# Gate modulation tiles early in the second stage, and a halo band over 128 rows

**Profile.** How to read it: one execution, slowest core, us unless ns; L and a number is a source line. 1 busy time by engine, 2 the same in 40 slices (tenths; PEclk the granted TensorE clock), 3 DMA queues, 4 the chain that set the end, 5 groups by cost and what they waited for, 6 DMA issues and landing times.

```text
span 516.4 us, 4354 instructions; the slowest of 8 cores (499.2 to 516.4 us)
## 1 busy us (share of the span) xinstructions
PE 411.8 (80%) x1644; PEld 325.6 (63%) x1644; DVE 392.4 (76%) x366; ACT 235.6 (46%) x237; POOL 9.4 (2%) x11
## 2 busy tenths in 40 slices
PE   3046596586577799999999999998999777979780
PEld 3035474465455577778888878886786665758460
DVE  1367798697598759878878636899978879978656
ACT  3222313313312365577665514775866744754230
POOL 0000000000000000000000000031000000000000
PEclk9658889787977788888888859999999899997976
DMA  8999999999999999999999847999999999999922
GB/s 233 298 320 350 341 323 310 343 348 328 338 339 315 347 339 345 343 338 340 336 309 317 259 150 258 322 352 337 343 352 343 327 326 343 347 343 328 289 108 81
DMA packets 24692, 160.25 MB, mean 310 GB/s; under 512 B 3008, under 2 KB 3136, under 8 KB 6368
## 3 DMA queue, kind: packets, MB, share of 16 engines
q1 hardware_dynamic: 23760, 157.42, 90.5%
q10 hardware_dynamic: 912, 2.56, 1.9%
HBM read 158.92 MB, written 1.05 MB: 310 GB/s over the span
## 4 chain that ended last, share of the span: by engine, by line
PE 48%; DMA 30%; DVE 15%; ACT 3%; issue 1%; SPq 1%; DVEq 0%; ACTq 0%
DMA raw<-w_mod 17%; PE ps L739 14%; PE ps L740 13%; PE ps L741 13%; DVE lo L523 8%; DMA raw<-w_out 6%; DMA raw<-w_up 6%; DVE raw L514 5%; ACT hi L361 3%; PE ps L744 2%; PE ps L810 2%; PE ps L828 2%; SPq L305 1%; PE ps L841 1%; PE ps L840 1%
## 5 line engine op out<-in xcount | busy, mean ns | idle before, releaser
L523 DVE TENSOR_TENSOR lo<-raw,hi 128x2048 fp32r<-128x2048 f32 (+2 forms) x104 | 226.1, 2185 | 62.7 <-ACT hi L361 62.4
L361 ACT CAST hi<-raw 128x2048 fp32r<-128x2048 f32 (+2 forms) x104 | 187.2, 1807 | 102.4 <-PE ps L741 41.8
L739 PE MATMUL ps<-hi,u_own 128*128 128x512 f32 x328 | 149.2, 455 | 73.8 <-DVE lo L523 73.4
L514 DVE CUSTOM_DVE_ANT_0 raw<-raw,c,columns_sb 128x2048 f32<-128x2048 f32 x48 | 112.6, 2347 | 41.4 <-DMA raw<-w_mod 41.3
L740 PE MATMUL ps<-lo,u_own 128*128 128x512 f32 x328 | 143.2, 436 | 0.0
L741 PE MATMUL ps<-hi,u_own 128*128 128x512 f32 x328 | 142.6, 435 | 0.0
L739 PEld LDWEIGHTS ps<-hi,u_own 128*128 128x128 f32 x328 | 71.3, 217 | 100.6 <-DVE lo L523 74.3
L741 PEld LDWEIGHTS ps<-hi,u_own 128*128 128x128 f32 x328 | 71.4, 218 | 16.1
L740 PEld LDWEIGHTS ps<-lo,u_own 128*128 128x128 f32 x328 | 71.8, 219 | 13.9 <-issue 0.2
L378 ACT CAST u_halo<-u_raw 128x128 fp32r<-128x128 f32 x16 | 4.8, 299 | 112.8 <-DVE u_raw L544 112.8
L739 PE MATMUL ps<-hi,y_t 128*128 128x512 f32 x64 | 26.6, 416 | 10.1 <-DVE lo L523 10.0
(11 more groups left out here) (91 smaller groups left out, 233.9 us busy)
## 6 DMA issues: line engine op xcount, KB each, us to landing
raw<-w_in SPq DMA_DIRECT2D x68, 1024.0 KB, 12.7
raw<-w_mod SPq DMA_DIRECT2D x48, 1024.0 KB, 12.0
raw<-w_up SPq DMA_DIRECT2D x16, 1024.0 KB, 16.4
raw<-w_out SPq DMA_DIRECT2D x10, 1024.0 KB, 17.0
raw<-w_out SPq DMA_DIRECT2D x8, 512.0 KB, 17.1
x_in<-xt ACTq DMA_DIRECT2D x4, 512.0 KB, 10.3
raw<-w_out SPq DMA_DIRECT2D x8, 256.0 KB, 15.9
arena<-w_grp SPq DMA_DIRECT2D x1, 1024.0 KB, 13.6
```

Of the source, the lines that this page charges most:

```text
L361: nc.scalar.copy(hi[:, m % HI, cols], raw[:, s, cols]).then_inc(w_hi, 1)
L514: nc.vector.tensor_tensor_reduce(out=tile, in0=tile, in1=c2[:], scale=0.5, scalar=bias[:, n:n + 1], op0=ALU.mult, op1=ALU.add, accum_out=m ...
L523: nc.vector.tensor_tensor(lo[:, s, cols], raw[:, s, cols], hi[:, m % HI, cols].bitcast(F32), ALU.subtract).then_inc(w_lo, 1)
L739: nc.tensor.matmul(ps[:, bank], a_hi, w_hi_part, start=first, stop=False)
```

**Old kernel.**

- time, median of 3: 515.51 us
- lowest and highest: 515.47, 522.31 us
- span of the profiled execution (core 7): 516.4 us
- spans of cores 0 to 6: 506.4, 499.2, 512.5, 508.7, 501.9, 504.7, 512.8 us
- mean granted clock, cores 1, 4, 5: 0.903 to 0.906
- mean granted clock, cores 2, 3, 6, 7: 0.853 to 0.855
- TensorE matmul, VectorE, ScalarE busy: 80%, 76%, 46% of the span
- moved: 160.25 MB, mean 310 GB/s
- L514, a modulation tile on VectorE: 48 times, 2347 ns
- L523, low part of a weight tile on VectorE: 104 times, 2185 ns

**Computes.**

```python
def _layer(x, c, w_ada, b_ada, w_in, ...):
    mod = jax.nn.silu(c) @ w_ada + b_ada
    shift, scale, gate = jnp.split(mod, 3, axis=-1)
    u = x * (1 + scale[:, None, :]) + shift[:, None, :]
    h = u @ w_in
    p_in, p_gate, q, k, v, a_gate, g_merge = jnp.split(...)
    y_pool = _pool_mixer(p_in, w_pool_grp, pool_scale) * jax.nn.silu(p_gate)
    y_attn = _sliding_window_attention(q, k, v, sinks) * jax.nn.silu(a_gate)
    g_pool, g_attn = jnp.split(jax.nn.sigmoid(g_merge), N_BRANCHES, axis=-1)
    merged = g_pool * (y_pool @ w_pool_up) + g_attn * (y_attn @ w_attn_up)
    out = merged @ w_out
    return _layernorm(DEEPNORM_ALPHA * x + gate[:, None, :] * out, ln_g, ln_b)
```

**Change tried.** The 16 gate tiles all stand behind tiles 3 to 36 of the second stage, where seven of them stood before; the last gate row is turned ahead of tile 62 and no longer ahead of tile 79. The halo part of the pooling band is held for all 128 halo rows and no longer for the last 32 alone (the further rows are zero in the band), so it is loaded with 256 KB for 64 KB and its product runs over 128 rows.

```diff
-GATE_AFTER = (2, 7, 12, 17, 22, 27, 32, 38, 44, 49, 53, 57, 60, 69, 73, 76)
+GATE_AFTER = (3, 5, 8, 10, 13, 15, 17, 19, 21, 23, 25, 27, 29, 31, 33, 36)
...
-AT_GATE = (53, 55, 60, 79)
+AT_GATE = (53, 55, 60, 62)
...
-            act.dma_start(band_halo[P - 32:], band_in).then_inc(band_landed, 16)
+            act.dma_start(band_halo[:], band_in).then_inc(band_landed, 16)
...
                     nc.tensor.matmul(dst, pool_in[:, 1, chunk], band[:, g], start=True, stop=False)
-                    ins = nc.tensor.matmul(dst, pool_in[P - 32:, 0, chunk], band_halo[P - 32:, g * T:(g + 1) * T],
-                                           start=False, stop=True)
+                    ins = nc.tensor.matmul(dst, pool_in[:, 0, chunk], band_halo[:, g * T:(g + 1) * T], start=False,
+                                           stop=True)
...
-            np.ascontiguousarray(band[T - 32:T].reshape(32, -1)))
+            np.ascontiguousarray(band[:T].reshape(T, -1)))
```

**After the run.** Faster: a run takes 0.84% less time than it did.

The changed kernel took 512.25 us (median of 13 executions) beside 515.79 us for the kernel before; the ratio is 0.9916, with a 95% interval of 0.989 to 0.9941. In a second comparison, made later, it was 0.9882 (0.9856 to 0.9909). The change makes the kernel faster by about 1% (0.8% and 1.2% in the two comparisons), where 2.0% was forecast. Some executions of every kernel here are a few per cent longer, with a lower clock on one half of the chip, and the ratios leave these out while the medians hold them, so that a ratio can differ from the quotient of the two medians beside it. The profiled execution of the changed kernel has a span of 511.6 us.

What follows compares the result with a forecast made beforehand. Transfers through a ring of eight weight slots and TensorE were taken to set the pace in turn. From 515.5 us: - 13.6 (lost transfers) - 0.5 (gate turn) + 0.6 (halo band) + 2.5 (given back) = about 505 us, range 496 to 517.

Steps and rivals of the forecast that it cites:

- The transfers fall to shares of 0.92 and 0.74 between 260 and 340 us: Second stage, slowest core: TensorE busy without a gap at clock 0.81 to 0.85, costing 13.6 us of transfer time.
- a forecast of 140: Tile 3 to tile 34 after the change: 31 weight and 15 gate tiles, 46 x 3.05 = 140 us, 135 before.
- TensorE is the limit from about 160 us on: Second stage of the slowest core: TensorE, not the transfers, sets the pace from there; transfers are full again from 340 us.
- Its products take as many columns as before: Larger halo band of the pooling: 0.6 us more transfer, with no more columns for its products.
- 13.6 us of lost transfer time: Slowest core, second stage, 260 to 340 us: 40 x 0.08 + 40 x 0.26, subtracted whole from 515.5 us.
- 3.05 us for 1 MB at 340 to 346 GB/s: Pace of tile transfers through the ring, against 2.6 us a tile on TensorE at full clock in the late stretch.
- some 13 us can be gained: Behind tile 34: 24 us less to transfer, some 13 us of it gainable with TensorE at 2.6 us a tile.
- 2 to 3 us given back where late tiles become TensorE bound: Late tiles of the second stage: some time lost again to TensorE, entered in the sum as +2.5 us.
- The rival, a late stretch at a clock of 0.8 and 520 us: Late, denser stretch: 45 tiles lose 10 us or more, the starved second stage another 8; chance of slower 0.09.

**Why the forecast had the sign right and the size wrong.**

The forecast was 505 us for 515.5 us, 10.5 us faster; measured was 4.3 us (ratio 0.9916) and in a second comparison 6.0 us (0.9882), so the size was off by about a factor of two. The forecast rested on moving nine gate tiles (modulation tiles, which VectorE reduces without TensorE) to a stretch in which the transfers waited for TensorE.

**The main cause of what was measured.** In the kernel before, the 16 pooling products of a core alternated between 128 rows (its own) and 32 (the halo) and took 6.7 to 9.2 us for 3.7, and behind or within them every core had a time at half clock (the lower of the two levels, 1.2 GHz for 2.4): over the 20 us from the first halo product on the granted clock was 0.66 to 0.91 on the eight cores, and the DMA share 0.53 to 0.83, with a mean of 0.66. That is 6.8 us of transfer time lost for each core in the mean, of the 8.8 us that the eight cores lost in the mean between 260 and 340 us; TensorE was busy in all of these 20 us, and a weight tile keeps its slot of the ring until TensorE has used it. Either part of the change removes it. With the band over 128 rows alone the ratio was 0.9902: the stumble itself is gone, with a clock of 1.00 and a DMA share of 0.97 to 1.00 in those 20 us. With the gate tiles alone it was 0.9899: the stumble stays (clock 0.74 or 0.91), but there is work for the transfers that needs no TensorE, and the share was 0.93. Both together gave 0.9882 in the same comparison as the band alone, with intervals that overlap. The runs don't part the 0.19 us for each change of rows from the half clock, nor, within the gate tiles' part, the new places from the earlier turn of the last gate row.

**The transfers fall to shares of 0.92 and 0.74 between 260 and 340 us, and the change fills them.** Right: the share became 0.99 and 1.00. The time from tile 3 to tile 34 was 139 us for a forecast of 140, in part by luck: at the measured 336 GB/s the 46 tiles of 1 MB take 144 us, and only 46.7 MB or 45 tiles moved in these 139 us.

**TensorE is the limit from about 160 us on.** Too early. On the same core of the same execution the transfers were full from 160 to 260 us, and TensorE had 7.7 us of idle time, even at a clock of 0.79:

```profile
160.00:260.00 100.00, 92.31 (x355) 73.48 (x354) 79.83 (x91) 56.41 (x69) 0.00 (x0) 0.79 1.00 339
```

The loss began behind 260 us, and most of it with the pooling products.

**"Its products take as many columns as before", so the halo band only costs 0.6 us.** Wrong, and the step that missed the mechanism. The columns are the same; the rows are not, and each change of rows cost 0.19 us at full clock, with half clock on top; the band over 128 rows alone made the kernel faster by 1.0%. In the forecast all of the lost transfer time was laid to the amount of TensorE's work in the second stage; 9.4 of the 13.6 us lay in the 20 us from the first halo product on.

**13.6 us of lost transfer time, taken as the gain of the kernel.** This term was mis-sized, and it is the step that made the size wrong. It was read from core 7, whose clock was 0.81 for some 130 us up to the products. Not every core or execution has that: cores 0, 1, 4 and 5 of the same execution kept a higher clock and lost 3.4 to 7 us in the 20 us of the products (shares of 0.65, 0.73, 0.83, 0.83), and in the 23 executions of the kernel before behind the ratios of the two later comparisons, the slowest core's mean clock was 0.89 or more, for 0.854 here. In the first comparison it may be common: of the 11 executions of the changed kernel behind its ratio, 8 have at least two cores with a mean clock of 0.85 to 0.87, and for the kernel before the clocks of one execution alone are known. The mean loss of the four cores with the higher clock is 4.8 us, near the gains of 4.3 and 6.0 us; that this is the size that holds from one execution to the next is an estimate from one trace.

**3.05 us for 1 MB at 340 to 346 GB/s, so that some 13 us can be gained.** Off by 2%, against the gain. With all eight cores at a full share the stretches of the slowest core from 260 us on ran at 332 to 337 GB/s (332 to 341 over all cores), 3.12 us for 1 MB (1.049 MB at 336 GB/s). Over the 46 tiles from tile 3 to tile 34 and the 46 behind it that is 92 x 0.07 = 6 us. From 160 to 460 us the slowest core moved 322 GB/s x 300 us = 96.6 MB before and 333 x 300 = 99.9 MB after: 3.3 MB or 9.8 us gained, not 13.6. And the slowest core of the profile after is another one, with a clock of 0.72 in its first 160 us, ahead of the first moved tile; it moved 50.1 MB there for 51.5, which is 4.2 us back. 9.8 - 4.2 = 5.6 us, near the 4.8 us between the two spans. The Trainium skill, "HBM Reference", section Specifications (TRN2), puts the effective bandwidth of a core at about 358 GB/s; no core came above 348 GB/s in a stretch of 40 us here, and the 336 GB/s measured decide.

**2 to 3 us given back where late tiles become TensorE bound.** Neither shown nor refuted: with a third of the second stage's weight matmuls left out of the changed kernel the ratio was 0.9857 (0.9787 to 0.9928), for 0.9916 and 0.9882 with them, which is 3 or 1 us, and the intervals overlap. The same run shows how little relief of TensorE could still bring: a gain of 1.4% in all, where the forecast was 2.0% (its interval reaches to 2.1%).

**The rival, a late stretch at a clock of 0.8 and 520 us.** It did not come: the late stretch ran at 1.00 with TensorE busy for 58 of 60 us.

What stays open: why the clock halves at the row changes (it went with them, in all 24 core traces of kernels with 32 rows, and in none of the 32 with 128 rows and all three passes; in the kernel with the third pass left out as well it stood at 0.94 or more), and why the transfers carry 336 GB/s and not 343. All eight cores at a full share don't explain it by themselves, since they had that in the kernel before from 340 to 400 us too, at 340 to 346 GB/s. A run on fewer cores wasn't tried.

**What to carry to other kernels.**

A lost share of the transfers has a place in time: cut the stretch small enough to see whether it is spread over the stage (too much work) or sits behind one step (a stumble), because moving work and mending the step cure the same loss and don't add up. Don't size a gain by the slowest core of one execution: it lost 9.4 us in the 20 us where the cores with a higher clock lost 3.4 to 7. A product over 32 rows between products over 128 wasn't cheaper on TensorE here: filling it with zeros to 128 rows was worth 1% of the kernel.

**What the hardware showed that was not expected.**

- Alternating fp32 products of 128x128 over 128 and 32 rows: 0.42 us for a pair of records, 0.22 us without the change of rows.
- Half clock for some microseconds in and behind 8 such pairs of products, though TensorE was busy without a gap (20.00 of 20.00 us at a clock of 0.66); with equal rows the clock was 1.00 in the same place:

```profile
291.30:311.30 20.00, 20.00 (x107) 17.27 (x106) 14.13 (x12) 11.09 (x8) 0.00 (x0) 1.00 1.00 336
```

This is core 0 of the kernel with the band alone changed, 20 us from its first halo product: 107 matmuls for the 66 and 72 of the kernel before, with the gate tiles in the same places. Half clock is no sign of row changes by itself: core 4 of the changed kernel had 0.50 from 299 to 301 us, behind 1.9 us in which TensorE was idle.

- A granted clock of 0.81, between the two levels, on two cores of each half of the chip (cores 2 and 3, 6 and 7) for 110 to 145 us of the second stage, while the other cores of the same execution kept 1.00 in the like stretch (340 GB/s on core 1):

```profile
182.00:312.00 130.00, 128.85 (x525) 105.11 (x526) 95.61 (x103) 74.06 (x88) 0.00 (x0) 0.79 0.91 303
```
```profile
182.00:282.00 100.00, 94.45 (x457) 75.88 (x456) 84.35 (x96) 67.46 (x83) 0.00 (x0) 1.00 1.00 340
```

The first is core 7, the second core 1, both of the kernel before. The mean of the first is 0.79 and not 0.81, as it ends with the half clock of the products.
